# Memory attention run inside the gate projection, and the output weights prepared during the joined stage

## The diff under test

The memory stage is gone. Its preparation moves into the B part: `mem` is loaded by SP ahead of B, its statistics are taken on ACT ahead of B, it is normalised on DVE at tile 8 and transposed at tile 70, and its two weight groups go through the weight buffers as groups 3 and 4. K and V are computed between B and z. The `mq` weights become group 5, kept in `preb[0]`; the `z` weights are groups 6 to 9, multiplied by half the norm's weight. The z loop has 128 tiles in three PSUM banks; ACT takes a Tanh of z/2, and DVE computes (tanh + 1) times z/2, which is silu(z). From tile 16 on, every third tile starts a block of memory attention: its query tile with that z tile, its scores and Exps with the next, its output with the one after; SP stores it. The output weights are loaded (from the start of the joined stage) and cast (one sixteenth in every second delta step) by POOL into a tile that stays.

```diff
+        groups = [(w_in_v, 1536 + 512 * i, npre) for i in range(3)] + [(w_mem_v, 512 * i, nmem) for i in range(2)]
+        groups += [(w_in_v, 3088, npre)] + [(w_in_v, 3600 + 512 * i, npreh) for i in range(4)]
+        wdst = lambda g: wm if g == 5 else wbf[g % 2]
-        w_free = {2: (b_mm, 4 * NB), 3: (b_mm, 8 * NB), 4: (b_mm, 12 * NB), 5: (z_mm, 4 * NB), 6: (z_mm, 8 * NB), 7: (z_mm, 12 * NB)}
+        w_free = {2: (b_mm, 4 * NB), 3: (b_mm, 8 * NB), 4: (b_mm, 12 * NB), 5: (b_cv, 11 * NB), 6: (m_kmm, 6), 7: (m_kmm, 4), 8: (z_mm, 4 * NB), 9: (z_mm, 8 * NB)}
+        MB0, NMB = 16, 4 * NB
...
         def pool_program():
...
+            pool.dma_start(out=nmem[:, :, 0], in_=c.nmem_d).then_inc(gt_in, 16)
...
-            for g in range(4, 8):
+            pool.wait_ge(gt_in, 64)
+            pool.wait_ge(par_ready, 3)
+            for g in range(4, 10):
                 cast_w(g, 0, 1)
...
         def sp_program():
+            for t in range(2):
+                sp.dma_start(out=mt[t][:], in_=c.mem[t * 128:(t + 1) * 128, :]).then_inc(m_t, 16)
...
+                b = m_block(s, 4)
+                if b >= 0:
+                    store_m(b)
...
         def pe_program():
+                if s == NQK + 6:
+                    pe.wait_ge(b_ln, NQK)
+                    for t in range(2):
+                        pe.wait_ge(m_hb, t + 1)
+                        for kc in range(8):
+                            i = pe.transpose(c.psb(6 + t)[:, hs(kc)], mb[t][:, hs(kc)], c.identb[:])
...
+            pe.wait_ge(m_ht, 2)
+            pe.wait_ge(w_bf, 4)
+            for h in range(4):
...
+                    i = pe.matmul(ps[:, 6 + h % 2, 0:256], wbf[1][:, kc, hs(h)], hmT[:, kc, :], start=(kc == 0), stop=(kc == 7))
...
+            pe.wait_ge(w_bf, 5)
+            for kt in range(2):
...
+                    i = pe.matmul(ps[:, 6 + kt, :], hmT[:, kc, hs(kt)], wbf[0][:, kc, :], start=(kc == 0), stop=(kc == 7))
...
+            for s in range(LZ):
+                if s < ZS:
+                    g, cl, ct, tb = z_tile(s)
+                    if tb == 0 and cl == 0:
+                        pe.wait_ge(w_bf, g + 1)
+                    if s >= 3:
+                        pe.wait_ge(z_f, s - 2)
...
+                b = m_block(s, 0)
+                if b >= 0:
+                    if b >= 1:
+                        pe.wait_ge(m_q, b)
+                        i = pe.matmul(ps[:, 3, :], wm[:, kc, hs(h)], hT[:, kc, tb * 512:(tb + 1) * 512], start=(kc == 0), stop=(kc == 7))
...
+                b = m_block(s, 1)
+                if b >= 0:
+                    pe.wait_ge(m_q, b + 1)
+                    if b >= 1:
+                        pe.wait_ge(m_p, 2 * b)
...
+                        pe.matmul(ps[:, 4 + kt, :], mkT[:, b // NB, hs(kt)], mq[b % 2][:], start=True, stop=True).then_inc(m_s, 1)
+                b = m_block(s, 2)
+                if b >= 0:
+                    if b >= 1:
+                        pe.wait_ge(m_y, b)
+                    for kt in range(2):
+                        pe.wait_ge(m_p, 2 * b + kt + 1)
+                        pe.matmul(ps[:, 6, :], mvp[:, kt, b // NB, :], pT[2 * (b % 2) + kt][:], start=(kt == 0), stop=(kt == 1))
+                        pe.matmul(ps[:, 7, :], c.onesb[:], pT[2 * (b % 2) + kt][:], start=(kt == 0), stop=(kt == 1)).then_inc(m_o, 1)
...
         def act_program():
...
-                act.activation(out=fst[s % 4][:], in_=ps[:, s % 4, :], func=AF.Copy if s < 4 * NB else AF.Silu).then_inc(z_f, 1)
+                    act.activation(out=th[s % 4][:], in_=ps[:, s % 3, :], func=AF.Tanh).then_inc(z_th, 1)
...
+                    act.copy(mq[b % 2][:], ps[:, 3, :]).then_inc(m_q, 1)
...
+                        act.activation(out=pT[2 * (b % 2) + kt][:], in_=ps[:, 4 + kt, :], func=AF.Exp, scale=SCALE).then_inc(m_p, 1)
...
         def dve_program():
-            dve.wait_ge(gt_in, 48)
-            dve.wait_ge(par_ready, 2)
+            dve.wait_ge(gt_in, 64)
+            dve.tensor_scalar(npreh[:], npre[:], 0.5, None, ALU.mult).then_inc(par_ready, 1)
+            dve.wait_ge(par_ready, 3)
...
+                    dve.wait_ge(z_th, s + 1)
+                    dve.wait_ge(f_out[s % 4], 16 * ((NBC + s) // 4))
+                    dve.scalar_tensor_tensor(out=fst[s % 4][:], in0=th[s % 4][:], scalar=1.0, in1=ps[:, s % 3, :],
+                                             op0=ALU.add, op1=ALU.mult).then_inc(z_f, 1)
...
+                    dve.reciprocal(rec[:], ps[:, 7, :]).then_inc(m_rec, 1)
...
+                    dve.tensor_tensor(yst[b % 2][:], ps[:, 6, :], rec[:], ALU.mult).then_inc(m_y, 1)
```

In the joined stage's POOL program:

```diff
+            def load_wo(k):
+                if k >= 1:
+                    pool.wait_ge(w_cast, 4 * k)
+                pool.dma_start(out=wos[:], in_=w_out_v[:, 4 * k:4 * k + 4, :]).then_inc(w_load, 16)
+
+            def cast_wo(k):
+                if k % 4 == 0:
+                    pool.wait_ge(w_load, 16 * (k // 4 + 1 + 1))
+                if 8 <= k < 12:
+                    pool.tensor_tensor(c.wo[:, k, :], wos[:, k % 4, :], dwt[:, 0].to_broadcast([128, 1024]), ALU.mult).then_inc(w_cast, 1)
+                else:
+                    pool.tensor_copy(c.wo[:, k, :], wos[:, k % 4, :]).then_inc(w_cast, 1)
+
+            pool.dma_start(out=dwt[:, 0, :], in_=c.dw_d).then_inc(w_load, 16)
+            load_wo(0)
             decay(0)
...
             for s in range(NCH + 2):
                 if s - 2 >= H:
                     square(s - 2)
+                if s % WS == WS - 1 and s // WS < 16:
+                    cast_wo(s // WS)
+                    if s // WS % 4 == 3 and s // WS < 15:
+                        load_wo(s // WS // 4 + 1)
```

More of the change, by code:

```diff
@@ L433, in stage_proj @@
         fst = [T("fst%d" % i, [128, 512], BF16) for i in range(4)]
-        preb = [T("preb%d" % i, [128, SL + 4], BF16) for i in range(2)]
+        preb = [T("preb%d" % i, [128, max(SL, 4096) + 4], BF16) for i in range(2)]
         dg = [T("dg%d" % i, [128, 5, 128], BF16) for i in range(2)]
@@ L499, in pool_program @@
                 if g >= 2 and 0 <= part < 4:
+                    if g == 3 and part == 0:
+                        pool.wait_ge(gt_in, 64)
                     cast_w(g, part, 4)
@@ L518, in sp_program @@
             for s in range(ZS):
-                _, _, ct, tb, dst = z_tile(s)
+                _, _, ct, tb = z_tile(s)
                 sp.wait_ge(z_f, s + 1)
-                sp.dma_start(out=dst[ct, :, tb * 512:(tb + 1) * 512], in_=fst[s % 4][:]).then_inc(f_out[s % 4], 16)
+                sp.dma_start(out=c.szT_s[ct, :, tb * 512:(tb + 1) * 512], in_=fst[s % 4][:]).then_inc(f_out[s % 4], 16)
+                b = m_block(s, 4)
+                if b >= 0:
+                    store_m(b)
+            for b in range(NMB):
+                if MB0 + 3 * b + 4 >= ZS:
+                    store_m(b)
             gate_sp()
@@ L525, in sp_program @@
                 sp.wait_ge(f_out[i], 16 * ((NBC + ZS) // 4))
+            for i in range(2):
+                sp.wait_ge(m_out[i], 16 * (NMB // 2))
         def gate_pe():
@@ L626, in pe_program @@
+            pe.wait_ge(w_bf, 5)
+            for kt in range(2):
+                pe.wait_ge(m_kv, 3 + kt)
+                for kc in range(8):
+                    i = pe.matmul(ps[:, 6 + kt, :], hmT[:, kc, hs(kt)], wbf[0][:, kc, :], start=(kc == 0), stop=(kc == 7))
+                i.then_inc(m_kmm, 1)
+            for s in range(LZ):
                 if s == GM:
+                    pe.wait_ge(m_kv, 6)
                     gate_pe()
-                g, cl, ct, tb, dst = z_tile(s)
-                if tb == 0 and cl == 0:
-                    pe.wait_ge(w_bf, g + 1)
@@ L631, in pe_program @@
-                if s >= 4:
-                    pe.wait_ge(z_f, s - 3)
-                else:
-                    pe.wait_ge(b_fv, NBC - NQK)
-                for kc in range(8):
-                    i = pe.matmul(ps[:, s % 4, :], wbf[g % 2][:, kc, hs(cl)], hT[:, kc, tb * 512:(tb + 1) * 512],
-                                  start=(kc == 0), stop=(kc == 7))
-                i.then_inc(z_mm, 1)
-        def act_program():
+                if s < ZS:
[5 more added lines that the diff above has]
+                    else:
+                        pe.wait_ge(b_fv, NBC - NQK)
+                    for kc in range(8):
+                        i = pe.matmul(ps[:, s % 3, :], wbf[g % 2][:, kc, hs(cl)], hT[:, kc, tb * 512:(tb + 1) * 512],
+                                      start=(kc == 0), stop=(kc == 7))
+                    i.then_inc(z_mm, 1)
@@ new lines, in act_program @@
+        def act_program():
+            for t in range(2):
+                act.wait_ge(m_t, 32)
+                act.activation(out=junk[:], in_=mt[t][:], func=AF.Square, accum_out=mss[:, t, 0:1]).then_inc(m_ss, 1)
+                act.wait_ge(m_ss, 3 * t + 1)
+                act.activation(out=mss[:, t, 1:2], in_=mss[:, t, 0:1], func=AF.Ln, scale=1.0 / 1024, bias=c.cb[:, 0:1]).then_inc(m_ss, 1)
```

(9 more changed lines are left out.)

257 lines of the change are left out of this document (90 added, 167 removed).

## What the kernel has to compute

```python
h = rms_norm(x, norm_pre_w[l])
proj = h @ w_in[l]
aq, ak, av, bqkv, ba, bb, mq, z = jnp.split(proj, pts, axis=-1)
...
mkv = rms_norm(mem, mem_norm_w[l]) @ w_mem_kv[l]
mk, mv = (t.reshape(b, n_mem, M_HEADS, HEAD_DIM) for t in jnp.split(mkv, 2, axis=-1))
y_m = memory_cross_attention(mq.reshape(b, s, M_HEADS, HEAD_DIM), mk, mv)

mix = jnp.concatenate([y_a, y_b, y_m], axis=-1) * jax.nn.silu(z)
x = x + rms_norm(mix @ w_out[l], norm_post_w[l])
```

## Baseline

| | before |
|---|---|
| median of 3 runs | 3203.33 us (3200.73 to 3213.0) |
| the profiled execution's own time | 3238.81 us |
| span of its slowest core (core 2) | 3237.3 us |
| spans of all cores | 3183.0 to 3237.3 us |
| mean granted TensorE clock, core 2 | 0.910 |
| PE busy | 2732.7 us (84%) |
| ACT busy | 1747.4 us (54%) |
| DVE busy | 1553.0 us (48%) |
| POOL busy | 1115.2 us (34%) |

### Its profile

One profiled execution on the slowest core, in us unless ns is written; L12 is line 12 of the kernel. 1 busy time (PEld: TensorE's weight loads), 2 busy tenths in 40 slices (PEclk: granted clock), 3 DMA queues, 4 the chain that ended last, 5 costly groups with the idle time before them and its releaser, 6 DMA issues. The chain is left out here.

```text
span 3237.3 us, 97109 instructions; the slowest of 8 cores (3183.0 to 3237.3 us)
## 1 busy us (share of the span) xinstructions
PE 2732.7 (84%) x36370; PEld 1763.9 (54%) x36478; DVE 1553.0 (48%) x2522; ACT 1747.4 (54%) x4052; POOL 1115.2 (34%) x1012
## 2 busy tenths in 40 slices
PE   3788799999995999898999999999899994417887
PEld 1344444444443777676777777777677772103443
DVE  2565355520002555555556655665556664941222
ACT  2555377733333676666677666777677762201111
POOL 4555534300102333323333334443334332113333
PEclk9777688999997999999999999999999997758899
DMA  6443311223225222322222222222222312255665
GB/s 188 131 115 95 82 37 64 76 82 103 77 77 105 42 39 44 44 41 42 45 43 46 44 46 50 47 50 47 45 48 49 56 29 93 62 184 181 212 208 179
DMA packets 392804, 262.63 MB, mean 81 GB/s; under 512 B 257280, under 2 KB 363408, under 8 KB 392096
## 3 DMA queue, kind: packets, MB, share of 16 engines
q1 hardware_dynamic: 376832, 199.13, 26.3%
q0 software_dynamic: 15520, 57.27, 5.2%
HBM read 176.37 MB, written 79.95 MB: 79 GB/s over the span
## 5 line engine op out<-in xcount | busy, mean ns | idle before, releaser
L1317 ACT ACTIVATE sb_pT<-ps 128x384 bf16<-128x384 f32 (+1 forms) x2816 | 1137.9, 487 | 431.1 <-PE ps L1287 426.0
L1287 PE MATMUL ps<-sb_qt,sb_kT 128*128 128x384 bf16 (+1 forms) x2816 | 917.2, 328 | 99.2 <-ACT sb_pT L1317 72.8
L1304 PE MATMUL ps<-sb_vp,sb_pT 128*128 128x129 bf16 x8192 | 932.4, 222 | 43.3 <-DVE sb_rec L1341 20.7
L1304 PEld LDWEIGHTS ps<-sb_vp,sb_pT 128*128 128x128 bf16 x8192 | 699.8, 99 | 234.0 <-issue 71.6
L1287 PEld LDWEIGHTS ps<-sb_qt,sb_kT 128*128 128x128 bf16 x2816 | 276.4, 98 | 170.7 <-issue 114.2
L1233 POOL TENSOR_TENSOR sb_Sp<-sb_St,sb_EDC 128x512 f32<-128x512 f32 x126 | 140.6, 1116 | 574.7 <-DVE sb_St L1063 574.7
L636 PE MATMUL ps<-sb_hT,sb_wbf 128*128 128x512 bf16 x1254 | 275.4, 379 | 2.3 <-ACT sb_fst L653 0.9
L1036 DVE TENSOR_TENSOR sb_NI<-ps,sb_msk 128x256 f32<-128x256 f32 x256 | 108.6, 424 | 305.2 <-PE ps L925 304.8
L1037 DVE COPY sb_W<-ps 128x768 f32<-128x768 f32 x256 | 242.7, 948 | 0.0
L636 PEld LDWEIGHTS ps<-sb_hT,sb_wbf 128*128 128x128 bf16 x1280 | 125.1, 98 | 152.2 <-issue 1.8
L601 PE MATMUL ps<-sb_hT,sb_wbf 128*128 128x512 bf16 x753 | 199.4, 410 | 6.5 <-PEq L421 5.3
(11 more groups left out here) (203 smaller groups left out, 4221.0 us busy)
## 6 DMA issues: line engine op xcount, KB each, us to landing
sb_xt<-x SPq DMA_DIRECT2D x64, 512.0 KB, 5.1
sb_BQ<-bT_s SPq DMA_DIRECT2D x128, 192.0 KB, 4.4
sb_wst<-w_in POOLq DMA_DIRECT2D x11, 2048.0 KB, 13.2
szT_s<-sb_fst SPq DMA_DIRECT2D x128, 128.0 KB, 1.9
sb_EG<-grow_s SPq DMA_DIRECT2D x128, 128.0 KB, 4.6
sb_sz<-szT_s SPq DMA_DIRECT2D x8, 2048.0 KB, 9.5
out<-sb_yt POOLq DMA_DIRECT2D x32, 512.0 KB, 6.1
bT_s<-sb_fst SPq DMA_DIRECT2D x96, 128.0 KB, 1.9
```

The source lines that it names most:

```text
L1287: pe.matmul(ps[:, hh % 3, 0:w * 128], kT[:, g, n * 128:(n + 1) * 128], qt[b % 2][:, j * w * 128:(j + 1) * w * 128], start=True, stop=True) ...
L1304: i = pe.matmul(acc(j, a), pT[hh % NP][:, hs(a)], vp[:, kt, g, 0:129], start=(kt == 0 and a == 0), stop=(kt == NT - 1 and a == w - 1))
L1317: act.activation(out=pT[hh % NP][:, 0:w], in_=ps[:, hh % 3, 0:w], func=AF.Exp, scale=SCALE).then_inc(a_p, 1)
```

## Measured

Run time went down by 4.5%.

The kernel after takes 3065.18 us and 3061.17 us, against a median of 3208.16 us (4 runs) of the kernel before beside it: the ratio is 0.9548, with an interval of 0.9503 to 0.9594. The same kernel under another name, in a later set of runs, gave 3059.52 us (3 runs) and 0.9538 [0.9473, 0.9602]. The forecast was 3062 us, in a range of 3042 to 3095.

What follows compares the result with a forecast made beforehand. Each stage has its own limit: PE in the z part, DVE's reciprocal in the memory stage's loop. Terms sum to −142.5 us; 3238.8 becomes 3096, and the median 3203.3 − 141 = 3062 us, range 3042 to 3095.

Steps and rivals of the forecast that it cites:

- (b): Output stage start: PE's wait for the output weights goes, the gate load is late next; −38 us, ends −27 and −42.
- (c): Start of z: PE waits for POOL's chain of casts and load for the z weights; +22 us, 21 to 26.
- (g): Start of B: DVE's first work waits longer for the small parameter loads, queued with the memory's transfers; +2 us.
- Rival 1: Output stage keeps part of its wait, third `y_s` tile behind 5 MB of gates: 11 us less gain, 3073; chance 0.10.
- (d): Start of z: after idleness PE runs at half its clock for a while; +2 us, 1 to 3.3.
- (e): Attention blocks in the z part: 192 added matmuls at 0.216 us, no wait; +41.5 us, other end +10.
- (i): Joined stage start: 2 MB of output weights flow during its first loads, for which PE waits; +5 us, 0 to 10.
- (j): Joined stage: sixteen casts of output weights, 17.8 us on POOL, mostly covered by its waits; +1 us, ends 0 and 17.8.
- 2: Z part: ACT loads a table at each Tanh/Exp change; +32 us, up to +41, 3094 to 3103; chance 0.07.
- 3: Z part: DVE becomes the bound; at 1.5 us over per block +48 us, 3110; chance 0.05.
- 5: Z part: PE's granted clock falls to 0.72 or 0.64; at 0.64 +179 us, 3241, slower than before; chance 0.02.
- 4: Joined stage pays for all casts and for loads: +17 and +15 us on top, 3094; chance 0.05.

Runs made afterwards that it cites:

- weights only: The kernel before with only the output weights loaded and cast in the joined stage, memory stage kept: ratio to before 0.9858.
- attention only: The changed kernel with the output weights loaded and cast in the output stage as before, memory attention in the z part: ratio to before 0.9657.

## Looking back

### Why the prediction was right, and where it was off

The sum was −142.5 us; the seven stretches give −156.2, of which −11.2 are the joined stage's. Without that stage it is −145.0 measured against −143.5 forecast. The mechanism was right, and the sum is closer than its terms: (b) and (c) came out 4.7 and 1.7 us better than forecast and (g) 1.9 worse, and that these partly cancel is luck.

- **(a), (b).** −180.1, as read. The wait for the output weights went, −42.7 against −38. What came next was indeed the gate; its first block lands 12.5 us into the stage (median), where (b) took the 16.1 of core 2. The reason that (b) gave for its other end, −42, the output weights out of the way, is only a part of this: on four cores of before (0, 3, 4 and 6) the block landed after 12.9 to 13.3 us with the weights still in flight. Core 2 also reached its first output matmul 1.5 us sooner than the median core did (56.4 us against 57.9). Rival 1 came on three cores only, and small: the third `y_s` tile was issued as late as it said (20 us into the stage), but the first matmul waits for the gate and the second tile, and for the third PE then waits 2.9 us on core 2, 2.1 on core 5 and 0.3 on core 4. The queue's order has its price further on in the stage, where neither kernel differs.
- **(c) was right as a chain and off in two of its links.** From POOL's cast of group 4 to the first z matmul is 24.3 us (median; 26.0 forecast). K and V fill 7.3 us of PE, not 10.4: their 32 matmuls for K have 256 columns and take 0.11, and the step priced all 48 at 0.216. PE therefore waits 13.4 to 14.0, not 12. And "lies between, but under that load" did not hold on five of the eight cores, where POOL's casts alone make the chain, and held by 0.35 us on core 3. So a faster load alone would have gained next to nothing; the edit that issued it earlier and also cast group 6 ahead of group 5 gained 14.
- **(g) is the term that was mis-sized.** It was +2 and is +3.9 by the medians of the first convolution (8.1 us after B's first matmul before, 12.1 after). DVE's wait for the parameters grew by 3.3 us, and PE then stopped on all eight cores, for 1.9 to 4.3 us, where before it stopped on two, for 1.3 and 1.5. On core 3 the eight matmuls behind that stop take 0.45 us each and the first convolution's five 0.47, at half the clock. The step took one queue's delay and left out the second stop and the clock behind it. (h) is 1.2 where 1.5 was put in. That makes 25.5 − 1.7 + 1.9 − 0.3 = 25.4, and the median core shows 26.7; the other 1.3 us are not placed.
- **(d)** was priced from core 2 of before, whose clock in B was lower than on the others (23 matmuls in 8.25 us there, in 6.87 on core 4). In after the first 57 matmuls of z take 13.92 us, 1.6 more than at 0.216, inside its ends.
- **(e)** 41.5 forecast; the z part is 45.3 longer with (d) and (f) in it (44.5). The experiment with half of the output matmuls gives 0.205 a matmul against 0.216; by it (e) is 39.5, unless the later wait for both Exps took back a part, as its forecast allowed. No wait a block, and DVE at 72%, not 80%, since the product takes 0.685.
- **(i)** +5.6 against +5, and the experiment with the late load shows that it is the weights' load. **(j)** can't be told from the joined stage's spread: the casts take 20.0 us on POOL, and with them the stage is 1659.5 us (weights only) where it is 1663.8 without (before), but 1653.0 where it is 1646.7 without (attention only).
- **The rivals.** 2, 3 and 5 were settled: one table load; the reciprocal has no price; the clock was 1.00 in the z part. 4 would have made the joined stage 32 us longer, and it is longer in no kernel by more than its cores differ.
- **The profiled core.** Core 2 was one of the two that took 27 us longer in B. The prediction took differences at single places, not B's length, so this did little harm; a sum that had used the length would have been off by it.

### What to carry to other kernels

Work that waits for another engine in a stage of its own can be put, block by block, where that engine is idle; what it costs there is the bound engine's own time, matmul by matmul, and for the z part here it could be added up from rows to within 1 us. What a moved load costs lies in the queue: ask which transfers stand ahead of the small ones for which an engine waits, and give large blocks a queue of their own. A wait on PE can cost more than its length, when the matmuls after it run at the lower clock; taking away six waits of 43.8 us together gave 54 us.

### What the hardware showed that was not expected

DVE's short operations wait for POOL's casts. An addition of 128x256 elements with both inputs in SBUF takes 0.42 us (677.30 on core 1 above) and takes 7.77 us when POOL casts 128x4096 beside it (683.74 in after): it ends 0.3 us after the cast does. Four copies of 64x256, with one input each, took 6.85 us in after beside the cast of group 4, where they take 0.94 (676.18 above). An operation on 8 columns took 5.74 us, and 0.17 when the cast was made to wait for it. The Trainium skill ("SBUF — State Buffer", "SBUF: two separate sides") describes the shared port as an exclusive lock held for a whole instruction; the traces agree, with ends that coincide to 0.3 us. By the rows the addition begins 0.46 us ahead of the cast and waits all the same, on all eight cores of after; why is not shown. In the prediction this rule was weighed only for the joined stage. The slow operations cost nothing in after, where PE waited for POOL anyway, and 2.3 us as soon as that wait was taken away.
